# A hybrid encoder layer on eight cores: the middle stage moved in pieces between feed-forward matmuls, in 16 passes of 512 tokens

## The chip, the cores and the metric

The kernel runs on all eight cores of one Trainium2 chip. Each core takes one sequence of the batch (4096 tokens of 1024 channels, float32); the cores exchange nothing. The metric is device time of the slowest core in microseconds. Three runs of the kernel before gave 2711.78, 2720.96 and 2863.28 us, a median of 2720.96.

## What is computed

One encoder layer, on h of 4096 x 1024:

```
h = h + 0.5 * SwiGLU_1(RMSNorm(h))            # D_FF = 2816
u = RMSNorm(h) @ w_in                         # q 512 | k 128 | v 128 | pool channels 512
a = attention within +-128 tokens, 8 query heads over 2 key heads of 64,
    one sink logit per head in the denominator, rotary on 16 of 64 dims
p = (mean over 2/4/8/16 tokens - token) @ w_pool per group, * pool_scale
h = h + concat([a, p]) @ w_out
h = h + 0.5 * SwiGLU_2(RMSNorm(h))
out = RMSNorm_final(h)
```

SwiGLU(x) = (silu(x @ w_gate) * (x @ w_up)) @ w_down. Softmax runs over the keys of the query's own 128-token tile and its two neighbours. All weights arrive as float32.

## The kernel before

Tokens go in 32 tiles of 128. Matmuls are bfloat16; the residual h stays in SBUF in float32 (tile H, ten slots), and a token's row is one partition.

`order()` (L31) writes one list of steps by hand. Each engine's program walks through the whole list and issues only its own part of each step, so this list is the order of work on every engine; semaphores make an engine wait where another is not yet done. There are four passes of eight tiles. A pass has three stages, one after the other: the first feed-forward layer on its tiles (nine in pass 0, one tile ahead, since attention needs the next tile's keys), the middle stage tile by tile, and the second feed-forward layer. Between passes the finished tiles are normed, stored, and the next pass's x loaded into their slots and normed.

**Feed-forward** (`ffn_order`, L148): the 2816 hidden channels are 22 chunks of 128, in four blocks of 6, 6, 5 and 5. For a chunk and up to 512 tokens TensorE does eight gate matmuls (L396) and eight up matmuls (L400); ScalarE applies Silu out of PSUM (L559), VectorE multiplies by up into HID (L657). After a block come its down projections: per tile and half of the 1024 channels one matmul per chunk (L415), added to H by VectorE (L671). Gate and up use four PSUM banks, down two.

**Norm**: a "sq" step sums squares (on VectorE L638 or on ScalarE L533), "xn" makes the reciprocal root by Ln and Exp on ScalarE (L541, L545) and scales the row (L551), "flip" transposes it on TensorE (eight 128 x 128, L381), and VectorE multiplies by the gain on the way out (L650). use 0, 1, 2 and 3 are the norms before layer 1, the middle stage, layer 2 and the output.

**Middle stage**, per tile: projection (L427), rotary on VectorE (L686 to L694), head transposes (L435), then scores with keys on partitions: for each of two key heads and three key tiles one 512-column matmul over four query heads (L448), a mask added by a matmul with the identity (L451), Exp on ScalarE straight to bfloat16 (L585). The probabilities are thus already laid out for the product with V (L465), whose extra columns of ones, with a matmul for the sink (L467), give the denominator; ScalarE makes its reciprocal by Ln and Exp (L596, L599). Pooling is two groups of small matmuls (L484, L492), and the output projection L504.

**Transfers**: GpSimd issues the weight loads, which cast float32 to bfloat16 on the way (L738: 512 KB in SBUF for each chunk, four slots; L744: one block of down weights, one buffer), anew in each of the eight layer passes. It also multiplies the output by the final gain (L761). SP loads x (L774), after the store of the tile that held the slot has landed (L773), and stores the output (L782).

## Time and profile before

| | |
|---|---|
| median of three runs | 2720.96 us |
| profiled execution | 2718.18 us, span 2716.7 us on the slowest core |
| TensorE busy | 2409.6 us, 89% of the span |
| VectorE busy | 1026.2 us, 38% |
| ScalarE busy | 781.3 us, 29% |
| GpSimd busy | 206.5 us, 8% |
| moved by DMA | 181.10 MB at the destination; read from HBM 306.27 MB |

Busy time is a sum over the whole span. Matmuls are pipelined and their ends are modelled, so one matmul's busy time overlaps the next one's, and the distance from start to start is what a matmul costs. The page also gives the chain that ended last: followed back from the last instruction, at each step to what released it. The granted clock is the share of TensorE's full clock (2.4 GHz) that it had in a stretch; its two levels are 1.2 and 2.4 GHz.

### The profile page before, as it was taken

To read this page: it belongs to the slowest core of one execution; us is meant where nothing else is said; L and a number is where in the kernel's file an instruction comes from. 1 tells how busy PE (TensorE), PEld (TensorE's weight loads), DVE (VectorE), ACT (ScalarE), POOL (GpSimd) and SP (SyncE) were. 2 spreads that over 40 slices of the span, in tenths; PEclk is the share of its full clock that TensorE was granted. 3 is DMA by queue.
4 is the path that set the end of the run, shared out by engine and by line. 5 is a ranking of instruction groups with operands and counts; after the bars stand their busy time and mean duration, and the time that the engine had idled before them with its cause. 6 is when DMAs were issued, how large, how long until landed. Compare 5 with 4: busy or idle time off the path is not lost.

```text
span 2716.7 us, 35252 instructions; the slowest of 8 cores (2700.1 to 2716.7 us)
## 1 busy us (share of the span) xinstructions
PE 2409.6 (89%) x12076; PEld 1102.3 (41%) x12076; DVE 1026.2 (38%) x1635; ACT 781.3 (29%) x1536; POOL 206.5 (8%) x250
## 2 busy tenths in 40 slices
PE   4999888899779999899968999889995999888997
PEld 2444334344334434344423443434442444333443
DVE  3333355233423335523342333652334223552333
ACT  3111266211421027611151113651115111662103
POOL 0000000000210000000030000000003000000003
PEclk9999999899979999999988999999997999999999
DMA  5556200444554330044545442004444554004433
GB/s 133 85 90 107 53 1 1 70 70 67 120 116 78 59 59 1 1 70 70 87 125 99 70 70 47 1 1 72 83 80 131 88 89 80 1 1 71 70 59 89
DMA packets 61289, 181.10 MB, mean 67 GB/s; under 512 B 5056, under 2 KB 5184, under 8 KB 61120
## 3 DMA queue, kind: packets, MB, share of 16 engines
q0 software_dynamic: 51040, 144.23, 31.9%
q1 hardware_dynamic: 10080, 34.62, 4.0%
q8 instruction: 106, 1.74, 0.3%
q14 instruction: 63, 0.52, 0.1%
HBM read 306.27 MB, written 16.78 MB: 119 GB/s over the span
## 4 chain that ended last, share of the span: by engine, by line
PE 77%; ACT 6%; issue 6%; DMA 6%; DVE 4%; POOL 1%; SPq 0%; ACTq 0%; DVEq 0%; POOLq 0%
PE ps L396 23%; PE ps L400 22%; PE ps L415 21%; PE ps L504 5%; DMA out<-H 3%; PE ps L427 2%; PE pst L381 1%; DVE JUNK L638 1%; DMA H<-x 1%; ACT HID L585 1%; ACT RDEN L596 1%; DMA WGU<-wgu 1%; DVE XNT L650 1%; DVE HID L657 1%; PE ps L448 1%
## 5 line engine op out<-in xcount | busy, mean ns | idle before, releaser
L396 PE MATMUL ps<-XNT,WGU 128*128 128x512 bf16 (+2 forms) x2992 | 682.8, 372 | 5.0 <-DMA WGU<-wgu 3.0
L400 PE MATMUL ps<-XNT,WGU 128*128 128x512 bf16 (+2 forms) x2992 | 674.0, 368 | 0.0
L415 PE MATMUL ps<-WD,HID 128*128 128x512 bf16 x2816 | 623.1, 381 | 52.2 <-DVE HID L657 33.8
L559 ACT ACTIVATE SG<-ps 128x512 bf16<-128x512 f32 x374 | 214.0, 572 | 1484.1 <-PE ps L396 1484.0
L657 DVE TENSOR_TENSOR HID<-ps,SG 128x512 bf16<-128x512 f32 x374 | 246.8, 660 | 991.2 <-PE ps L400 983.0
L671 DVE SCALAR_TENSOR_TENSOR H<-ps,H 128x512 f32<-128x512 f32 x512 | 352.8, 691 | 292.9 <-PE ps L415 292.8
L415 PEld LDWEIGHTS ps<-WD,HID 128*128 128x128 bf16 x2816 | 259.6, 98 | 413.4 <-issue 140.0
L396 PEld LDWEIGHTS ps<-XNT,WGU 128*128 128x128 bf16 x2992 | 288.4, 99 | 337.5 <-issue 20.3
L400 PEld LDWEIGHTS ps<-XNT,WGU 128*128 128x128 bf16 x2992 | 288.1, 98 | 329.1 <-issue 11.2
L738 POOL DMA_DIRECT2D WGU<-wgu x172 | 92.1, 536 | 1911.8 <-PE ps L400 1905.6
L381 PE MATMUL pst<-IDB,XN 128*128 128x128 bf16 x768 | 73.1, 252 | 163.2 <-DVE XNT L650 103.7
L504 PE MATMUL ps<-WOUT,MIXT 128*128 128x512 bf16 x512 | 128.1, 407 | 41.7 <-DVE MIXT L712 41.7
L427 PE MATMUL ps<-WIN,XNTB 128*128 128x512 bf16 (+1 forms) x768 | 148.7, 351 | 8.6 <-DVE XNTB L650 8.6
L638 DVE SCALAR_TENSOR_TENSOR JUNK<-H 128x1024 bf16<-128x1024 f32 x83 | 116.6, 1405 | 68.6 <-DMA H<-x 66.1
L381 PEld LDWEIGHTS pst<-IDB,XN 128*128 128x128 bf16 x768 | 58.5, 113 | 180.8 <-issue 175.6
L551 ACT ACTIVATE XN<-H,ST 128x1024 bf16<-128x1024 f32 x96 | 110.2, 1148 | 15.1 <-ACT ST L545 1.7
L585 ACT ACTIVATE HID<-ps 128x512 bf16<-128x512 f32 x188 | 99.3, 597 | 50.6 <-PE ps L451 49.3
L427 PEld LDWEIGHTS ps<-WIN,XNTB 128*128 128x128 bf16 x768 | 75.0, 99 | 75.9 <-issue 16.2
L650 DVE TENSOR_TENSOR XNT<-pst,GFM 128x1024 bf16<-128x1024 bf16 x64 | 78.2, 1222 | 65.8 <-PE pst L381 65.6
L504 PEld LDWEIGHTS ps<-WOUT,MIXT 128*128 128x128 bf16 x512 | 51.2, 103 | 109.8 <-issue 63.9
L761 POOL TENSOR_TENSOR H<-H,GFIN 128x1024 f32<-128x1024 f32 x32 | 80.9, 2539 | 101.2 <-ACT H L618 101.2
L448 PE MATMUL ps<-QT,KT 64*128 64x512 bf16 x188 | 65.5, 403 | 8.9 <-ACT KT L579 8.9
(74 smaller groups left out, 973.8 us busy)
## 6 DMA issues: line engine op xcount, KB each, us to landing
WGU<-wgu POOLq DMA_DIRECT2D x176, 512.0 KB, 5.5
WD<-wd POOLq DMA_DIRECT2D x16, 1536.0 KB, 14.7
WD<-wd POOLq DMA_DIRECT2D x16, 1280.0 KB, 10.5
H<-x SPq DMA_DIRECT2D x32, 512.0 KB, 4.8
out<-H SPq DMA_DIRECT2D x32, 512.0 KB, 5.2
WIN<-win POOLq DMA_DIRECT2D x1, 2560.0 KB, 30.8
WOUT<-wout POOLq DMA_DIRECT2D x1, 2048.0 KB, 25.2
BPOOL<-bpool POOLq DMA_DIRECT2D x1, 640.0 KB, 16.1
```

Of the source, the lines that this page charges most:

```text
L381: i = e.transpose(out=PST[:, k, :], in_=XN[:, xs, k * 128:(k + 1) * 128], identity=IDB[:])
L396: i = e.matmul(out=PS[bg][:, 0:nn], lhsT=wv[:, 0, k, :], rhs=XNT[:, k, o:o + nn], start=(k == 0), stop=(k == 7))
L400: i = e.matmul(out=PS[bu][:, 0:nn], lhsT=wv[:, 1, k, :], rhs=XNT[:, k, o:o + nn], start=(k == 0), stop=(k == 7))
L415: i = e.matmul(out=PS[bk][:], lhsT=HID[:, ci, li * 128:(li + 1) * 128], rhs=WD[:, ci, nh * 512:(nh + 1) * 512], start=(ci == 0), stop=(ci ...
L427: i = e.matmul(out=PS[bk][:, 0:cn], lhsT=XNTB[:, t % 2, k, :], rhs=WIN[:, k, co:co + cn], start=(k == 0), stop=(k == 7))
L504: i = e.matmul(out=PS[bk][:], lhsT=MIXT[:, t % 2, c, :], rhs=WOUT[:, c, nh * 512:(nh + 1) * 512], start=(c == 0), stop=(c == 7))
L551: e.activation(out=XN[:, xs, :], in_=H[:, t % HS, :], func=AF.Copy, scale=stat(t, use, 3)).then_inc(normed, 1)
L559: e.activation(out=SG[:, k % 2, 0:nn], in_=PS[bank_of("gate", g, gi)][:, 0:nn], func=AF.Silu).then_inc(psum_free[bank_of("gate", g, gi)], 1)
L585: e.activation(out=PT[:, t % 2, kv, bi, :], in_=PS[bk][:], func=AF.Exp, scale=0.125).then_inc(psum_free[bk], 1)
L638: e.scalar_tensor_tensor(out=JUNK2[:], in0=H[:, t % HS, :], scalar=1.0, in1=H[:, t % HS, :], op0=ALU.mult, op1=ALU.mult, accum_out=stat(t, ...
L657: e.tensor_tensor(out=HID[:, ci, o:o + nn], in0=PS[bu][:, 0:nn], in1=SG[:, nth[("gu", g, gi)] % 2, 0:nn], op=ALU.mult).then_inc(psum_free[ ...
L671: e.scalar_tensor_tensor(out=H[:, t % HS, nh * 512:(nh + 1) * 512], in0=PS[bk][:], scalar=0.5, in1=H[:, t % HS, nh * 512:(nh + 1) * 512], ...
```

## The change

- **Passes**: 16 in place of eight layer passes. A pass is one layer on four tiles (five in the first, three in the last of layer 1), so 512 tokens and one gate group; layers alternate, layer 1 of the next four tiles before layer 2 of these.
- **Hosting**: `units(s)` lists a pass's matmul groups (gate, up, down). The middle stage of four tiles is cut into steps (`mid_steps`, `tail_steps`), each with a place counted in units, scaled so that they spread over the units of one layer-1 pass (the last four tiles: over layer 2's pass before last). Steps and units are merged by place. Norms of the next pass are placed in the same way. The down projections of a block come after the first chunk of the next block or pass.
- **PSUM**: four banks rotate over gate, up and down; four over all middle steps and flips.
- **Attention**: queries on partitions. One score matmul per head, 384 key columns; VectorE scales, adds the mask and takes the row's minimum of the negated scores; ScalarE exponentiates with that as bias and sums; VectorE divides. Then 24 transposes per tile ("turn") bring the keys onto partitions, with a ScalarE copy each eight, and V products go to the two halves of one bank.
- **SiLU** as tanh: ScalarE takes tanh(gate/2), VectorE makes (tanh + 1) * gate, and then the product with up; the factor 0.5 moves to the down add.
- **Norm**: all squares on ScalarE; the reciprocal root on GpSimd ("rstd": add, then power -0.5, on one element per partition); the final scaling in one VectorE instruction.
- **Weights**: pass 0 casts layer 1 as before, and SP writes each piece back to HBM in bfloat16; GpSimd casts layer 2 from HBM to HBM during pass 1 ("recast"). From then on SP loads bfloat16.
- **Queues**: output stores and x loads from tile 5 on are issued by GpSimd. H has nine slots; layer 1's norm reads x from a second small buffer (XS).

The core of the diff ("..." marks what is left out):

```diff
-NPASS = 4
-TPP = 8
-HS = 10
+HS = 9
...
+PASSES = [(0, 0)]
+for _g in range(7):
+    PASSES += [(0, _g + 1), (1, _g)]
+PASSES += [(1, 7)]
+NPASS = len(PASSES)
...
+def hosted(s):
+    layer, g = PASSES[s]
+    if layer == 0:
+        return g - 1 if g > 0 else None
+    return 7 if g == 6 else None
...
+def units(s):
+    out = []
+    for b, chunks in enumerate(BLOCKS):
+        for ci, c in enumerate(chunks):
+            for gi in range(len(pass_groups(s))):
+                out.append(("gate", s, c, gi))
+                out.append(("up", s, c, gi))
+            if ci == 0 and (b > 0 or s > 0):
+                ps, pb = (s, b - 1) if b > 0 else (s - 1, 3)
+                out += [("down", ps, pb, t, nh) for t in pass_tiles(ps) for nh in range(2)]
+    if s == NPASS - 1:
+        out += [("down", s, 3, t, nh) for t in pass_tiles(s) for nh in range(2)]
+    return out
...
+def norm_steps(t, use, at, lag=1.0):
+    return [(at, ("sq", t, use)), (at + lag, ("rstd", t, use)), (at + lag + 0.5, ("xn", t, use)),
+            (at + 2.5 * lag + 1.0, ("flip", t, use))]
...
+    for i, k in enumerate(tiles):
+        o = base + 18.0 * i
+        if k + 1 in proj:
+            out += proj_steps(k + 1, o)
+        if i > 0:
+            out += tail_steps(k - 1, o)
+        for c in range(4):
+            at = o + 7 + 2 * c
+            out += [(at, ("score", k, c)), (at + 0.9, ("exp", k, c))]
+        out += [(o + 14.6, ("prob", k))]
+        out += [(o + 10, ("pool_d", k)), (o + 15, ("pool_y", k))]
+        if k + 2 in proj:
+            out += norm_steps(k + 2, 1, o + 11.5)
+    out += tail_steps(tiles[-1], base + 18.0 * 4, short=True)
+    return out
...
+def tail_steps(k, o, short=False):
+    if short:
+        at = [0, 0.6, 1.2, 2.2, 4, 5, 6]
+    else:
+        at = [3, 5, 6, 8, 12, 14, 15.2]
+    out = [(o + at[j], ("turn", k, j)) for j in range(len(block_of(k)))]
+    out += [(o + at[3], ("attn", k)), (o + at[4], ("out", k, 0)), (o + at[5], ("out", k, 1))]
+    out += norm_steps(k, 2, o + at[6], 0.7 if short else 1.0)
+    return out
...
+            if u[0] == "up" and u[3] == len(pass_groups(s)) - 1:
+                places.append((x + 0.1, ("load_gu", s * NCH + u[2] + 4)))
+            if u[0] == "down" and u[3] == pass_tiles(u[1])[-1] and u[4] == 1:
+                places.append((x + 0.1, ("load_wd", u[1] * 4 + u[2] + 1)))
+            if u[0] == "down" and u[2] == 3 and u[4] == 1 and PASSES[u[1]][0] == 1:
+                t = u[3]
+                places += [(x + 0.5, ("sq", t, 3)), (x + 1.0, ("rstd", t, 3)), (x + 1.1, ("final", t)),
+                           (x + 1.5, ("store", t))]
+                if t + HS < NT:
+                    places.append((x + 3, ("load_h", t + HS)))
...
+        if s == 1:
+            for k in range(26):
+                c = k * 17 // 26
+                places.append((fills.index(("up", s, c, 0)) + 0.2 + 0.01 * k, ("recast", k, c)))
+        p = hosted(s)
+        if p is not None:
+            steps = mid_steps(p, 1 <= p <= 6)
+            last = max(x for x, _ in steps)
+            first = 0.0 if 1 <= p <= 6 else 4.5
+            scale = (len(fills) - 2.0 - first) / last
+            places += [(first + x * scale, st) for x, st in steps]
...
+                elif kind == "score":
+                    _, t, c = s
+                    js = block_of(t)
+                    if c == 0:
+                        e.wait_ge(*free("heads", js[-1]))
+                    for kv in range(2):
+                        e.wait_ge(*turns_before(*s, kv))
+                        k0 = js[0] % 4
+                        i = e.matmul(out=PS[bank(*s, kv)][:, 0:128 * len(js)],
+                                     lhsT=QT[kv * 64:(kv + 1) * 64, t % 2, c, :],
+                                     rhs=KT[kv * 64:(kv + 1) * 64, k0:k0 + len(js), :], start=True, stop=True)
...
+                elif kind == "turn":
...
+                    for h in range(8):
+                        i = e.transpose(out=to[:, h * 128:(h + 1) * 128], in_=P[:, h, k0:k0 + 128],
+                                        identity=IDB[:])
+                    i.then_inc(psum_full[bank(*s)], 1)
...
+                    e.activation(out=TH[:, k % 2, 0:nn], in_=PS[bank(*s)][:, 0:nn], func=AF.Tanh,
+                                 scale=0.5).then_inc(tanh_done, 1)
...
+                            e.wait_ge(exp_done, k - 7)
+                        e.wait_ge(*full(*s, kv))
+                        e.scalar_tensor_tensor(out=SC[:, h, 384 - n:384], in0=PS[bank(*s, kv)][:, 0:n], scalar=-0.125,
+                                               in1=MASK[:, m0:m0 + n], op0=ALU.mult,
+                                               op1=ALU.add).then_inc(psum_free[bank(*s, kv)], 1)
+                    for kv in range(2):
+                        e.wait_ge(*free(*s, kv))
+                    e.tensor_reduce(out=NM[:, t % 2, c:8:4], in_=SC[:, c:8:4, 384 - n:385], axis=AX.X,
+                                    op=ALU.min).then_inc(least_done, 1)
...
+                elif kind == "prob":
...
+                    e.wait_ge(exp_done, 2 * nth("score", t, 3))
+                    e.reciprocal(out=RD[:, t % 2, :], in_=DEN[:, t % 2, :]).then_inc(rden_done, 1)
+                    e.wait_ge(rden_done, nth(*s))
+                    for h in range(8):
+                        i = e.tensor_scalar(out=P[:, h, 384 - n:384], in0=P[:, h, 384 - n:384], scalar1=RD[:, t % 2, h:h + 1],
+                                            scalar2=None, op0=ALU.mult)
+                    i.then_inc(prob_done, 1)
...
+                if kind == "up":
...
+                    k = nth(*g) - 1
+                    e.wait_ge(tanh_done, k + 1)
+                    e.scalar_tensor_tensor(out=SG[:, k % 2, 0:nn], in0=TH[:, k % 2, 0:nn], scalar=1.0,
+                                           in1=PS[bank(*g)][:, 0:nn], op0=ALU.add,
+                                           op1=ALU.mult).then_inc(psum_free[bank(*g)], 1)
+                    e.wait_ge(*free(*g))
+                    e.wait_ge(*full(*s))
+                    e.tensor_tensor(out=HID[:, hid_slot(ps, c), o:o + nn], in0=PS[bank(*s)][:, 0:nn],
+                                    in1=SG[:, k % 2, 0:nn], op=ALU.mult).then_inc(psum_free[bank(*s)], 1)
...
+                elif kind == "final":
+                    t = s[1]
+                    e.wait_ge(rooted, nth("rstd", t, 3))
+                    e.scalar_tensor_tensor(out=H[:, t % HS, :], in0=H[:, t % HS, :], scalar=RS[:, 3, t:t + 1],
+                                           in1=GFIN[:], op0=ALU.mult, op1=ALU.mult).then_inc(final_done, 1)
...
+                elif kind == "recast":
+                    k = s[1]
+                    e.wait_ge(*full(*last_up(NCH + s[2])))
+                    if k < NCH:
+                        if k >= 2:
+                            e.wait_ge(gu_recast[k % 2], 16 * (k // 2))
...
+                elif kind == "rstd":
+                    _, t, use = s
+                    e.wait_ge(summed, nth("sq", t, use))
+                    e.tensor_scalar(out=SS[:, use, t:t + 1], in0=SS[:, use, t:t + 1], scalar1=1e-6, scalar2=None,
+                                    op0=ALU.add).then_inc(eased, 1)
+                    e.wait_ge(eased, nth(*s))
+                    e.tensor_tensor(out=RS[:, use, t:t + 1], in0=SS[:, use, t:t + 1], in1=POWER[:],
+                                    op=ALU.pow).then_inc(rooted, 1)
...
+                elif kind == "load_h" and s[1] >= 5:
+                    t = s[1]
+                    if t >= HS:
+                        e.wait_ge(out_stored[t % HS], 16 * (t // HS))
+                    e.dma_start(out=H[:, t % HS, :], in_=x_d[t * 128:(t + 1) * 128, :]).then_inc(h_in[t % HS], 16)
+                elif kind == "store":
+                    t = s[1]
+                    e.wait_ge(final_done, nth("final", t))
+                    e.dma_start(out=out_d[t * 128:(t + 1) * 128, :], in_=H[:, t % HS, :]).then_inc(out_stored[t % HS], 16)
...
+                if kind == "load_gu":
+                    n = s[1]
+                    if n < NCH:
+                        e.wait_ge(*gu_ready(n))
+                        e.dma_start(out=wgu_b[0][n], in_=WGU[:, n % 4, :]).then_inc(gu_kept[n % 4], 16)
+                    elif n < NPASS * NCH:
+                        layer, c = PASSES[n // NCH][0], n % NCH
...
+                        e.dma_start(out=WGU[:, n % 4, :], in_=wgu_b[layer][c]).then_inc(gu_in[n % 4], 16)
...
```

## Rows read from the trace of the kernel before

**Rows 1.** The page: busy us by engine; the chain that ended last, by engine.

```profile
PE 2409.6 (89%) x12076; PEld 1102.3 (41%) x12076; DVE 1026.2 (38%) x1635; ACT 781.3 (29%) x1536; POOL 206.5 (8%) x250
PE 77%; ACT 6%; issue 6%; DMA 6%; DVE 4%; POOL 1%; SPq 0%; ACTq 0%; DVEq 0%; POOLq 0%
```

**Rows 2.** Windows: middle stages, feed-forward stretches, then start, seams and tail, each summed.

```profile
core 2: us, PE busy (x) PEld busy (x) DVE busy (x) ACT busy (x) POOL busy (x), PEclk, DMA share, GB/s
314.00:491.00 177.00, 141.30 (x814) 66.01 (x812) 89.31 (x176) 103.32 (x230) 0.00 (x0) 0.92 0.00 1
1007.00:1160.00 153.00, 127.19 (x755) 59.98 (x753) 83.11 (x162) 99.02 (x217) 0.00 (x0) 0.96 0.00 1
...
sum 638.50, PE 523.36 PEld 244.38 DVE 335.28 ACT 394.65 POOL 0.00; mean PE 130.84 PEld 61.09 DVE 83.82 ACT 98.66 POOL 0.00
...
1160.00:1388.00 228.00, 222.99 (x1024) 98.51 (x1022) 71.32 (x103) 33.05 (x54) 17.74 (x27) 0.99 0.45 77
...
sum 1866.90, PE 1822.17 PEld 820.90 DVE 592.64 ACT 267.19 POOL 138.05; mean PE 227.77 PEld 102.61 DVE 74.08 ACT 33.40 POOL 17.26
...
0.00:46.60 46.60, 9.10 (x73) 7.17 (x74) 17.34 (x25) 21.59 (x39) 3.05 (x9) 1.00 0.74 181
...
1388.00:1441.00 53.00, 17.01 (x102) 9.74 (x101) 24.46 (x29) 30.43 (x57) 17.35 (x8) 0.64 0.52 159
...
sum 211.30, PE 64.09 PEld 37.04 DVE 98.29 ACT 119.46 POOL 68.46; mean PE 12.82 PEld 7.41 DVE 19.66 ACT 23.89 POOL 13.69
```

**Rows 3.** Chain that ended last, in order of time: start us, us, what.

```profile
532.84 1.74 PE ps L400 x8
535.68 20.88 PE ps L415 x96
```

**Rows 4.** Timeline of TensorE in a middle stage: start us, us, instructions, idle before.

```profile
1026.34 4.49 PE L427 MATMUL ps<-WIN,XNTB 128*128 128x512 bf16 x24
1030.67 3.62 PE L504 MATMUL ps<-WOUT,MIXT 128*128 128x512 bf16 x16
1034.12 0.44 PE L435 MATMUL pst<-IDB,U 128*128 128x128 bf16 x5
...
1039.23 0.61 PE L381 MATMUL pst<-IDB,XN 128*128 128x128 bf16 x8
1039.68 0.81 PE L465 MATMUL ps<-HID,VAUG 128*128 128x512 bf16 x3
...
1047.94 3.61 PE L504 MATMUL ps<-WOUT,MIXT 128*128 128x512 bf16 x16 [1.41 <-DVE MIXT L712]
```

**Rows 5.** Groups by line and shape: busy us, mean ns; idle before, releaser.

```profile
L657 DVE TENSOR_TENSOR HID<-ps,SG 128x512 bf16<-128x512 f32 x330 | 228.1, 691 | 944.4 <-PE ps L400 936.2 <-ACT SG L559 8.2
L657 DVE TENSOR_TENSOR HID<-ps,SG 128x384 bf16<-128x384 f32 x22 | 12.3, 557 | 42.0 <-PE ps L400 42.0
L650 DVE TENSOR_TENSOR XNT<-pst,GFM 128x1024 bf16<-128x1024 bf16 x64 | 78.2, 1222 | 65.8 <-PE pst L381 65.6
L559 ACT ACTIVATE SG<-ps 128x512 bf16<-128x512 f32 x330 | 197.1, 597 | 1396.7 <-PE ps L396 1396.6
L551 ACT ACTIVATE XN<-H,ST 128x1024 bf16<-128x1024 f32 x96 | 110.2, 1148 | 15.1 <-ACT ST L545 1.7
L761 POOL TENSOR_TENSOR H<-H,GFIN 128x1024 f32<-128x1024 f32 x32 | 80.9, 2539 | 101.2 <-ACT H L618 101.2
```

**Rows 6.** The page's DMA queues: packets, MB, share of 16 engines.

```profile
q0 software_dynamic: 51040, 144.23, 31.9%
q1 hardware_dynamic: 10080, 34.62, 4.0%
```

**Rows 7.** Timeline of SP's queue at the second seam: start us, us, issue.

```profile
1391.68 0.39 SPq L782 DMA_DIRECT2D out<-H  x1
1397.51 0.33 SPq L774 DMA_DIRECT2D H<-x  x1
```

**Rows 8.** The page: group of all flips, busy us, mean ns.

```profile
L381 PE MATMUL pst<-IDB,XN 128*128 128x128 bf16 x768 | 73.1, 252 | 163.2 <-DVE XNT L650 103.7
```

More of the change, by code:

```diff
@@ new lines, in norm_steps, with proj_steps, mid_steps @@
+def norm_steps(t, use, at, lag=1.0):
+    return [(at, ("sq", t, use)), (at + lag, ("rstd", t, use)), (at + lag + 0.5, ("xn", t, use)),
+            (at + 2.5 * lag + 1.0, ("flip", t, use))]
+def proj_steps(t, at):
+    return [(at, ("proj", t, 0)), (at + 1, ("proj", t, 1)), (at + 2, ("proj", t, 2)), (at + 4, ("heads", t))]
+def mid_steps(g, ahead):
+    tiles = mid_tiles(g)
+    proj = first_tiles(g) if g < 7 else [29, 30, 31]
+    out = []
+    base = 0.0
+    if not ahead:
+        for t in proj[:2] if g == 0 else proj[:1]:
+            out += norm_steps(t, 1, base)
+            base += 3.0
+    if g == 0:
+        out += proj_steps(0, base)
+        base += 5.0
+    base += 1.0
+    for i, k in enumerate(tiles):
[13 more added lines that the diff above has]
+    return out
@@ L237, in squares_on_dve @@
-    def squares_on_dve(t, use):
-        if use == 0:
-            return t % 2 == 0
-        if use == 1:
-            return t > 2 and t % TPP not in (1, 2)
-        if use == 2:
-            return t % TPP != TPP - 1
-        return t % 2 == 1
-    sq_n = {}
-    for s in STEPS:
-        if s[0] == "sq" and squares_on_dve(s[1], s[2]):
-            sq_n[(s[1], s[2])] = len(sq_n) + 1
-        if s[0] == "final" and squares_on_dve(s[1], 3):
-            sq_n[(s[1], 3)] = len(sq_n) + 1
+        if kind in ("gate", "up", "down"):
+            bank = ffn_turns % 4
+            ffn_turns += 1
+            turn[s] = (bank, taken[bank])
+            taken[bank] += 1
+        elif kind == "score":
+            for kv in range(2):
+                bank = 4 + mid_turns % 4
+                mid_turns += 1
+                turn[s + (kv,)] = (bank, taken[bank])
+                taken[bank] += 1
+        elif kind in ("flip", "proj", "heads", "turn", "attn", "pool_d", "pool_y", "out"):
+            bank = 4 + mid_turns % 4
+            mid_turns += 1
+            turn[s] = (bank, taken[bank])
+            taken[bank] += 1
@@ L253, in build_program @@
+        count(kind, s)
+    xn_flips = [("flip",) + s[1:] for s in STEPS if s[0] == "xn"]
+    gates = [s for s in STEPS if s[0] == "gate"]
+    xs_tiles = [s[1] for s in STEPS if s[0] == "load_xs"]
     nc = bass.Bass("TRN2", target_bir_lowering=False)
@@ L342, in full @@
[L342 removed]
+            return psum_full[turn[key][0]], turn[key][1] + 1
         def free(*key):
[L345 to L364 removed]
@@ new lines, in hid_slot, with first_pass_of, second_pass_of, rows_ready @@
+        def hid_slot(s, c):
+            return gu_number(s, c) % HIDS
+        def first_pass_of(t):
+            return PASSES.index((0, 0 if t < 5 else (t - 1) // 4))
+        def second_pass_of(t):
+            return PASSES.index((1, t // 4))
+        def rows_ready(t, use):
+            if use == 0:
+                return h_ready(t) if t < HS else (xs_in[xs_tiles.index(t) % 2], 16 * (xs_tiles.index(t) // 2 + 1))
+            if use == 1:
+                return free("down", first_pass_of(t), 3, t, 1)
+            if use == 2:
+                return free("out", t, 1)
+            return free("down", second_pass_of(t), 3, t, 1)
@@ L370, in tensor_program, with rows, flip_to, psb @@
+        def rows(t, use):
+            return XS[:, xs_tiles.index(t) % 2, :] if use == 0 and t >= HS else H[:, t % HS, :]
+        def flip_to(t, use):
+            if use == 1:
+                return XNTB[:, t % 2, :, :]
+            s = first_pass_of(t) if use == 0 else second_pass_of(t)
+            li = pass_tiles(s).index(t)
+            return XNT[s % 2][:, :, li * 128:(li + 1) * 128]
+        def psb(*key):
+            return PS[bank(*key)][:].bitcast(BF16)
         def tensor_program(e):
+            e.wait_ge(id_in, 16)
@@ L508, in h_done @@
[L508 to L527 removed]
+                    _, t, nh = s
@@ new lines, in tensor_program @@
+                    if nh == 0:
+                        if t == 0:
+                            e.wait_ge(wout_in, 16)
+                        e.wait_ge(*free("attn", t))
+                        e.wait_ge(*free("pool_y", t))
+                    e.wait_ge(*turns_before(*s))
+                    for c in range(8):
+                        i = e.matmul(out=PS[bank(*s)][:], lhsT=MIXT[:, t % 2, c, :],
+                                     rhs=WOUT[:, c, nh * 512:(nh + 1) * 512], start=(c == 0), stop=(c == 7))
```

1120 lines of the change are left out of this document (462 added, 658 removed).

## Prediction, made before the change was run

> **What bounds the kernel now.** I read the page's busy table and its chain of waits first, then busy time by stage, and then single stretches. TensorE is busy 89% of the 2716.7 us span, and the chain that ends last runs 77% on it [rows 1]. That mean hides three kinds of stretch, and the windows part them [rows 2]. The eight feed-forward stretches take 1866.9 us, with TensorE busy in 1822.2 of them at a granted clock of 0.99: little is to be had there. The four middle stages take 638.5 us; TensorE is busy in 523.4 and the clock is granted at 0.92 to 0.96. The start, the three seams between passes and the tail take 211.3 us, with TensorE busy in 64.1, and at a seam the granted clock is 0.64. So about 115 + 147 us are TensorE waits, and they lie where the change moves work. The profiled execution took 2718.18 us, 1.5 above its span and 0.1% below the median of 2720.96; I sum the span.
>
> **TensorE's work afterwards.** Prices are start-to-start distances at the full clock, since a busy time overlaps the next instruction's.
> - Feed-forward: eight 512-column matmuls take 1.74 us, six for the down projection 20.88/16 = 1.305 us [rows 3]. Gate and up stream 2 layers x 22 chunks x 16 x 4096 columns = 2,883,584 columns, 704 groups of eight: 1222 us. The 2816 down matmuls at 0.2175 take 612. Sum 1834 us, the same columns as now.
> - Middle, per 128-token tile [rows 4]: projection 4.33 us (1026.34 to 1030.67; regrouped, same columns); output 3.45; eight transposes 0.45 (1039.23 to 1039.68), so 0.056 each. Three flips 1.35, five head transposes 0.28, 16 small pooling matmuls at 0.056 0.90. New: scores as eight 384-column matmuls, 3072 columns, 1.30; 24 transposes of probabilities ("turn") 1.35; six 512-column products with V 1.30. Removed: the mask, sink-row and old score matmuls. Sum 14.26 us against the period of 17.3 now (1030.67 to 1047.94), x32 = 456 us.
>
> Together 2290 us. The two score matmuls of a pair lie on different halves of the rows, and the V products on different halves of the columns. No row shows such pairs; I take no gain, and at best half of 1.30 + 1.30 us, 42 us in all.
>
> By the Trainium skill (TensorE: Matmul & The Clock Gate, Part 4: PE-mode transpose) a transpose costs some 275 ns inside a kernel, and by that price the 752 turns would add 207 us, not 42. Row 1039.23 has eight of them issued in 0.45 us, so it disagrees.
>
> **Who else must keep up.** In a pass that hosts a middle stage TensorE needs 114.6 + 4 x 13.8 = 170 us (the use-0 flip falls in other passes). VectorE [rows 5]: 44 gate/up instructions (the second is the new tanh form of SiLU) and 32 down adds at 0.69 make 52 us; 32 scores at 0.557 make 18; 16 row minima of 770 elements lie between 0.69 and 1.22, say 0.95, 15; 32 scalings of probabilities between 0.1 and 0.557, 3 to 18; eight flips and four finals at 1.22, 15; the rest 15. Sum 118 to 133 us. ScalarE: 22 tanh at 0.60, 20 row-wide squares and copies and 12 turn copies of 1024 elements at 1.15, 32 exps and 24 smaller copies at about 0.6: 84 us. Both fit beside 170 us; squares leave VectorE, table loads go; nothing is saved by that, as neither is the bound.
>
> **Weights.** Each pass streams 11.5 + 5.8 = 17.3 MB of bfloat16, now through SP's queue. That queue moved 34.62 MB in 4.0% of the span, 319 GB/s when busy; GpSimd's casting queue 144.23 MB in 31.9%, 166 GB/s [rows 6]. A feed-forward pass of 115 us needs 151 GB/s: hidden, and without that cover a pass would take what the queue takes. The 26 loads of a pass stand alone on SP after pass 0, so nothing else waits behind them.
> - Pass 0 must cast everything as it goes: 18 more gate/up chunks and four down blocks (15.2 MB), constants 5.6 MB, 125 us; and on the other queue write the copy back (17.3 MB), x and tables, 63 us. 188 us on shared engines against 132 us of TensorE: +50, as the last of it may spill over. Bounds: 0 if the queues overlap freely, +75 if TensorE also falls to its 1.2 GHz level between chunks.
> - Pass 1 recasts layer 2: 104 us beside its own 54, in 170: +10. DRAM to DRAM is in no row. Bounds 0 and +40: GpSimd waits for the copy before last ahead of the next rstd.
>
> **Start, tail, seams.** Start: 5 tiles of x (2.6 MB, 8 us), four casts (2.1 MB, 12.6 us), one norm and flip: gate at 28 us, not 46.6 (the first edge window of [rows 2]). Tail: a last tile's down add, norm, scaling and a store of some 5 us: 12. The seams go: down projections follow the next chunk, and norms of the next pass are placed 15 units apart.
>
> **The wait I expect to be new.** Now SP issues a store, waits for it to land and only then loads x into the slot: 1391.68 to 1397.51, 5.8 us [rows 7]. The change keeps that wait but moves it to GpSimd, where the next tile's rstd stands behind it: load_h of tile t has place x+3, the rstd of t+1 place (x+2)+1, and the load comes first. VectorE stands in "final" until that rstd comes, and behind it are the down adds and gate products that free TensorE's four banks. One round: 5.8 + 0.3 issue + 0.5 for two GpSimd instructions on one element (between nothing and twice 2.5, its 1024-wide product) + 1.22 = 8 us. Four rounds run 28 us after the first down projection; TensorE without stall would do ten units meanwhile, 6 x 1.09 + 4 x 1.74 + 2.6 of middle work = 16 us. Loss 12 us in each of the six passes that load tiles 9 to 31: 72 us. Bounds 0 (other loads or banks cover it) and 20 each, 120.
>
> **Small hand-offs.** The middle stages idle TensorE 115 us now, 3.6 per tile, at 17.3 us a tile. Afterwards a tile has some 36 us, so I take a third, 1.2 us, 40 in all; bounds 0 and 115.
>
> **Sum:** 28 + 2290 + 50 + 10 + 72 + 40 + 12 = 2502 us; with the 1.5 above the span **2504 us**, 8% below now.
>
> **Rivals.**
> - *Nothing waits*: the banks cover the store rounds and pass 0 keeps up. 28 + 2290 + 12 + 20 = 2350, and 2308 with paired matmuls. For: the engines' loads. Against: the same store-to-load order sets the seams now. 15%.
> - *Fine interleaving stalls TensorE*: it runs strictly in order, and some 700 middle steps each wait for another engine. At the 3.6 us per tile of now and locks at 120: 2502 + 75 + 48 = 2625, up to 2720. 16%.
> - *Transposes don't overlap*: each turn then costs its own duration, 0.252 us as the mean of the flips now [rows 8], in place of 0.056: 752 x 0.196 = 147, 2649 us. Against: the eight of 1039.23 overlap. 3%. By the figure of the Trainium skill given above it would be 2667 us.
> - *Slower, by the clock*: without the middle stages and seams TensorE never rests, on all eight cores, and is granted less throughout. At 0.80, midway between a seam's 0.64 and a middle stage's 0.96, 2290/0.80 + 40 = 2902 us; it decides from a mean of 2290/2732 = 0.84 down. Against: stretches of 228 us at 98% busy are granted 0.99 now. 5%. The Trainium skill (the same page, Part 1: The HAM clock gate) tells one to budget 13/16 of the clock for dense matmul on all cores, which would give 2858 us; the feed-forward row, at 0.99, disagrees with it.
>
> **How the numbers follow.** The forecast, 2440 to 2580, has 58%; 3% is left for what I don't see, counted slower. The bounds of the parts run from 2308 to 2750; 2370 to 2660 leaves out about a tenth on each side. A measurement of this kernel tells 2%, some 54 us, from no change. Faster: 58 + 15 + 12 of the second rival's 16 = 85%. Same: its other 4 and the transposes' 3, which 18 us more carry past that line = 7%. Slower: 8%.
>
> **What would show it.** Right: no stretch with a clock near 0.64 after the start; feed-forward groups still 1.74 us; "store" to "load_h" some 6 us on GpSimd with an rstd behind, and VectorE's longest waits in "final" on it; pass 0 near 180 us with gates waiting for WGU. Wrong: turns above 0.1 us each, gates waiting for weights after pass 2, or VectorE above 75% busy.

## The result and the profile after

The changed kernel takes 2620.7 us (median; 2619.5 to 2622.9) against 2720.96 before: ratio 0.965, 95% interval 0.962 to 0.968, so 3.5% faster. Ratios compare only executions in the faster of the chip's two states (2716.4 us before), and where a median below takes in a slow execution, the median of the fast ones alone is up to 2.4 us lower. I forecast 2504, 117 us less. The sign is right, but under half of the gain came: 2620.7 lies outside 2440 to 2580, to which I gave 58%, and inside the wide range of 2370 to 2660 only. The page of the changed kernel, which answers [rows 1] and [rows 6]:

```profile
span 2619.3 us, 39272 instructions; the slowest of 8 cores (2587.4 to 2619.3 us)
PE 2337.9 (89%) x12708; PEld 1133.9 (43%) x12708; DVE 1380.9 (53%) x2381; ACT 805.9 (31%) x1541; POOL 185.5 (7%) x401
...
PEclk8878799998999989999999989999899999999998
DMA  9988879644325432354324443254423543333442
...
q1 hardware_dynamic: 98352, 280.28, 33.1%
q0 software_dynamic: 21504, 83.24, 16.0%
...
PE 73%; DMA 14%; DVE 4%; issue 4%; POOL 2%; ACT 2%; another core or an unknown queue 0%; SPq 0%; DVEq 0%; POOLq 0%; ACTq 0%
PE ps L430 40%; PE ps L442 19%; PE ps L465 5%; PE ps L551 4%; DMA out<-H 3%; DMA wgu2b<-wgu 3%; DMA WGU<-wgu 3%; DMA WGU<-wgu1b 2%; PE ps L499 2%; PE ps L453 1%; DMA H<-x 1%; DMA wgu1b<-WGU 1%; DVE H L731 1%; POOL RS L782 1%; PE ps L487 1%
```

VectorE at 53% and ScalarE at 31% are not the bound by their load. The DMA row is at 7 to 9 in the first seven slices, and PEclk shows 7 and 8 in five of them. The chain gives 14% to DMA, most of it under three names: stores (out<-H), the recast (wgu2b<-wgu) and weight loads. So the windows were cut by pass, at the first matmul of each. Rows: start of the kernel, pass 0, pass 1, one plain pass (2), one hosted pass (3), the last pass, the end.

```profile
core 6: us, PE busy (x) PEld busy (x) DVE busy (x) ACT busy (x) POOL busy (x), PEclk, DMA share, GB/s
0.00:31.10 31.10, 4.87 (x41) 3.95 (x42) 4.96 (x5) 12.33 (x16) 7.93 (x21) 1.00 0.92 220
31.10:242.50 211.40, 145.06 (x908) 90.91 (x907) 69.69 (x124) 27.77 (x56) 21.13 (x38) 0.84 0.97 190
242.50:487.30 244.80, 188.60 (x1021) 88.16 (x1022) 111.44 (x217) 76.79 (x155) 21.43 (x45) 0.88 0.83 147
487.30:603.50 116.20, 116.20 (x569) 53.91 (x568) 58.38 (x82) 23.83 (x37) 5.66 (x13) 1.00 0.50 163
603.50:793.50 190.00, 174.29 (x982) 83.23 (x981) 114.07 (x211) 76.68 (x153) 14.41 (x31) 0.96 0.35 117
2464.50:2585.00 120.50, 114.71 (x529) 51.30 (x527) 57.67 (x81) 17.51 (x30) 5.65 (x12) 1.00 0.44 149
2585.00:2619.30 34.30, 8.90 (x40) 3.77 (x40) 10.21 (x12) 4.60 (x8) 5.65 (x12) 0.66 0.15 62
```

Read against [rows 2]: a plain pass is TensorE and nothing else, 116.20 busy of 116.20 at a granted clock of 1.00; all six of its kind take 115.7 to 116.2. The seams are gone. Pass 0 took 211 us where I had 132 + 50 = 182, pass 1 245 where I had 170 + 10 + 5 = 185 (the 5 are hand-offs). Those two hold 89 of the 117 us. Their DMA shares are 0.97 and 0.83, the highest after the start. The other 28 lie in the start (31 against 28) and behind pass 1, where the ring of stores and loads and the finals (both below) cost more than the sum had. What stood still in pass 1 (waiter, what it waits for: us, times, longest):

```profile
POOL wgu2b L771 <- DMA wgu2b<-wgu: 87.6, 14, 11.4
...
PE ps L430 <- DMA WGU<-wgu1b: 42.1, 7, 12.6
ACT XN L580 <- POOL RS L782: 40.1, 7, 20.1
...
PE ps L453 <- ACT XN L580: 22.2, 5, 18.8
```

and its DMA (busy share in 40 slices of the pass; queue: packets, MB, share; then issue, KB, median us to landing; last, the first recast after the three neighbouring slices at 0):

```profile
DMA  5940997999899000897999996299887996989775
...
q0 software_dynamic: 1136, 17.83, 57.2%
q1 hardware_dynamic: 6210, 17.86, 25.6%
...
wgu2b<-wgu POOLq DMA_DIRECT2D x22, 512.0 KB, 11.9
WGU<-wgu1b SPq DMA_DIRECT2D x18, 512.0 KB, 21.9
...
342.02 1.06 POOL L771 DMA_DIRECT2D wgu2b<-wgu  x2 [21.60 <-PE ps L430]
```

57.2% of 245 us is 140 us for the recast, 127 GB/s, where I had priced 104; pass 1's own loads took 63 where I had 54. Two readings fit these rows. *Queue order*: GpSimd waits 87.6 us for recasts to land and rstds stand behind these waits (ACT XN waits 40.1 us for POOL RS, and TensorE's flips 22.2 us for XN). *Bytes*: 203 us of transfers beside 170 of TensorE, so TensorE's own weights come late (42.1 us of waits).

The third place was foreseen. GpSimd around the first down projections of pass 3 in the changed kernel (start, duration, line, what; in brackets the idle time before and what ended it):

```profile
616.26 0.57 POOL L782 TENSOR_TENSOR RS<-SS,POWER 128x1 f32<-128x1 f32 x1
618.82 0.63 POOL L798 DMA_DIRECT2D out<-H  x1 [1.99 <-DVE H L731]
622.37 0.53 POOL L794 DMA_DIRECT2D H<-x  x1 [2.92 <-DMA out<-H]
622.97 0.22 POOL L779 TENSOR_SCALAR SS<-SS 128x1 f32<-128x1 f32 x1
623.34 0.57 POOL L782 TENSOR_TENSOR RS<-SS,POWER 128x1 f32<-128x1 f32 x1
625.89 0.62 POOL L798 DMA_DIRECT2D out<-H  x1 [1.98 <-DVE H L731]
631.86 0.54 POOL L794 DMA_DIRECT2D H<-x  x1 [5.35 <-DMA out<-H]
```

This is the ring of the forecast: store, wait for it, load, and only then the next tile's rstd, which releases the final that its store waits for. A round is 7.07 us (618.82 to 625.89), the next 9.5.

### The profile page after: what moved, and what is told of

Its sections match the earlier page's. It is cut to its first block, busy times and chain, and to the rows that moved or that the text cites. A ratio compares the mean times of both kernels' runs of the same rounds, so it can differ in the third digit from the quotient of the medians.

```text
span 2619.3 us, 39272 instructions; the slowest of 8 cores (2587.4 to 2619.3 us)
## 1 busy us (share of the span) xinstructions
PE 2337.9 (89%) x12708; PEld 1133.9 (43%) x12708; DVE 1380.9 (53%) x2381; ACT 805.9 (31%) x1541; POOL 185.5 (7%) x401
## 4 chain that ended last, share of the span: by engine, by line
PE 73%; DMA 14%; DVE 4%; issue 4%; POOL 2%; ACT 2%; another core or an unknown queue 0%; SPq 0%; DVEq 0%; POOLq 0%; ACTq 0%
PE ps L430 40%; PE ps L442 19%; PE ps L465 5%; PE ps L551 4%; DMA out<-H 3%; DMA wgu2b<-wgu 3%; DMA WGU<-wgu 3%; DMA WGU<-wgu1b 2%; PE ps L499 2%; PE ps L453 1%; DMA H<-x 1%; DMA wgu1b<-WGU 1%; DVE H L731 1%; POOL RS L782 1%; PE ps L487 1%
## 5 line engine op out<-in xcount | busy, mean ns | idle before, releaser
L430 PE MATMUL ps<-XNT,WGU 128*128 128x512 bf16 (+2 forms) x5984 | 1314.6, 376 | 82.8 <-DMA WGU<-wgu1b 42.1
L565 ACT ACTIVATE TH<-ps 128x512 f32<-128x512 f32 (+1 forms) x374 | 213.1, 570 | 1077.0 <-PE ps L430 1076.8
L643 DVE SCALAR_TENSOR_TENSOR SG<-TH,ps 128x512 bf16<-128x512 f32 (+1 forms) x374 | 244.7, 654 | 527.1 <-ACT TH L565 526.0
L648 DVE TENSOR_TENSOR HID<-ps,SG 128x512 bf16<-128x512 f32 (+1 forms) x374 | 247.0, 660 | 179.6 <-PE ps L430 162.3
L610 ACT ACTIVATE P<-SC,NM 128x385 bf16<-128x385 f32 (+1 forms) x256 | 154.1, 604 | 207.1 <-DVE NM L705 206.4
L465 PE MATMUL ps<-WIN,XNTB 128*128 128x288 bf16 (+2 forms) x768 | 153.6, 344 | 15.4 <-DVE XNTB L665 15.4
L572 ACT ACTIVATE JUNK<-H 128x1024 bf16<-128x1024 f32 x105 | 110.5, 1052 | 173.6 <-DVE H L660 122.2
L700 DVE SCALAR_TENSOR_TENSOR SC<-ps,MASK 128x384 f32<-128x384 f32 (+1 forms) x256 | 127.7, 541 | 26.4 <-PE ps L487 26.2
L705 DVE TENSOR_REDUCE NM<-SC 128x2 f32<-128x770 f32 (+1 forms) x128 | 120.3, 940 | 13.5 <-DVE SC L700 0.5
L580 ACT ACTIVATE XN<-H,RS 128x1024 bf16<-128x1024 f32 x73 | 83.5, 1143 | 106.2 <-POOL RS L782 106.0
L615 ACT ACTIVATE PT<-ps 128x1024 bf16<-128x1024 bf16 x94 | 94.5, 1022 | 34.3 <-PE ps L499 34.0
```

The lines of the kernel that those rows point to most:

```text
L430: i = e.matmul(out=PS[bank(*s)][:, 0:nn], lhsT=w[:, 0 if kind == "gate" else 1, k, :], rhs=XNT[ps % 2][:, k, o:o + nn], start=(k == 0), st ...
L465: i = e.matmul(out=PS[bank(*s)][:, 0:nn], lhsT=XNTB[:, t % 2, k, :], rhs=WIN[:, k, o:o + nn], start=(k == 0), stop=(k == 7))
L565: e.activation(out=TH[:, k % 2, 0:nn], in_=PS[bank(*s)][:, 0:nn], func=AF.Tanh, scale=0.5).then_inc(tanh_done, 1)
L610: e.activation(out=P[:, h, 384 - n:385], in_=SC[:, h, 384 - n:385], func=AF.Exp, scale=-1.0, bias=NM[:, t % 2, h:h + 1], accum_out=DEN[:, ...
L643: e.scalar_tensor_tensor(out=SG[:, k % 2, 0:nn], in0=TH[:, k % 2, 0:nn], scalar=1.0, in1=PS[bank(*g)][:, 0:nn], op0=ALU.add, op1=ALU.mult) ...
L648: e.tensor_tensor(out=HID[:, hid_slot(ps, c), o:o + nn], in0=PS[bank(*s)][:, 0:nn], in1=SG[:, k % 2, 0:nn], op=ALU.mult).then_inc(psum_fre ...
```

## The experiments

The first four start from the changed kernel, the next four from the one with the late final, the last three from the one with later copies. Pass lengths are those of the slowest core, from first matmul to first matmul.

**Recast with semaphores of its own** (own_sems)

```
...
-                        if k >= 2:
-                            e.wait_ge(gu_recast[k % 2], 16 * (k // 2))
-                        e.dma_start(out=wgu_b[1][k], in_=wgu_d[1][k]).then_inc(gu_recast[k % 2], 16)
+                        e.dma_start(out=wgu_b[1][k], in_=wgu_d[1][k]).then_inc(gu_recast[k], 16)
...
```

> Each of the 22 gate/up recasts of pass 1 has a semaphore of its own, so that GpSimd no longer waits for the landing of the recast before last; pace and bytes of the recast stay. Changed kernel: pass 1 (first matmul of pass 1 to first of pass 2) 244.8 us, whole kernel 2621. Theory A, 'queue order': pass 1 is long because GpSimd, in order, stands before a recast until an earlier one has landed, and the rstds (and with them the norms and flips) stand behind it. Then pass 1 falls to about 190 us and the kernel to 2566. Theory B, 'bytes': pass 1 is long because the recast takes more of the DMA engines' time than I assumed (203 us of work in the pass, at a mean share of 0.83). Then pass 1 stays at 225 to 245 us and the kernel at 2600 to 2621, with the DMA share above 0.85.

Measured 2628.9 us, ratio 0.970 (0.963 to 0.977), no gain. Pass 1 of this kernel (waits, then a DMA issue):

```profile
PE ps L430 <- DMA WGU<-wgu1b: 66.2, 6, 18.7
...
PE ps L453 <- ACT XN L580: 2.4, 4, 1.2
...
WGU<-wgu1b SPq DMA_DIRECT2D x18, 512.0 KB, 34.4
```

GpSimd no longer waits for recasts, but pass 1 is 249 us, and TensorE's own weights now land after 34.4 us instead of 21.9: the recasts crowd them sooner. The queue order was real, as TensorE's waits for norms fall from 22.2 to 2.4 us; but its waits for weights grow from 42.1 to 66.2, so taking the order away gains nothing. Queue order falls as what sets the length; bytes stays, though pass 1 and the kernel lie 4 and 8 us above the ranges that I gave it, and the DMA share is 0.83, not above 0.85.

**No recast** (no_recast)

```
...
-                places.append((fills.index(("up", s, c, 0)) + 0.2 + 0.01 * k, ("recast", k, c)))
...
-                        e.dma_start(out=WGU[:, n % 4, :], in_=wgu_b[layer][c]).then_inc(gu_in[n % 4], 16)
+                        e.dma_start(out=WGU[:, n % 4, :], in_=wgu_b[0][c]).then_inc(gu_in[n % 4], 16)
...
-                    kept = wd_b[layer][rs, :].rearrange("(c p) n -> p c n", p=128)
+                    kept = wd_b[0][rs, :].rearrange("(c p) n -> p c n", p=128)
...
```

> The recast of layer 2's weights is left out, and layer 2 reads layer 1's bfloat16 copy: its products are taken with the wrong weights, everything else is as in the changed kernel. Whatever the mechanism, if the recast is the cause, pass 1 falls from 244.8 to 175 to 190 us and the kernel from 2621 to 2551 to 2566. Rival C, 'late loads': pass 1's own bfloat16 loads are late by themselves, since they follow pass 0's write-back. Then pass 1 stays above 215 us. Step 1's term for the recast was 10 us: by that the kernel would be 2611.

Measured 2562.4 us, ratio 0.944 (0.943 to 0.946): 58 us less. Pass 1:

```profile
240.50:425.40 184.90, 178.20 (x1021) 85.87 (x1022) 111.25 (x217) 76.90 (x155) 8.39 (x19) 0.98 0.31 101
```

184.9 us is pass 1 without the recast, so the recast cost 60 us there. TensorE is busy 178.2 us at a clock of 0.98, against 188.6 at 0.88 for the same instructions: some 10 of the 60 are the lower granted clock, 50 are idle time. Pass 1's own loads take 54 us of the DMA engines here, as priced; beside the recast they took 63.

**load_h later** (late_load_h)

```
-                    places.append((x + 3, ("load_h", t + HS)))
+                    places.append((x + 8, ("load_h", t + HS)))
```

> One place in the order: load_h of tile t+9 from x+3 to x+8, so that no rstd stands behind its wait for the store. The prediction's lock (12 us in each of six passes): passes 3, 5, 7, 9, 11 fall from 188 to 191 us to 176 to 179, pass 13 as well, and the kernel from 2621 to about 2549 (2545 to 2570). Rival: the lock is only the last visible of several waits; VectorE's final then waits for the next link (square, rstd, final in turn: a round of 4.4 us, as in the last pass, where there is no load), and the gain is 2 to 5 us per pass, the kernel 2590 to 2610.

Measured 2546.8 us, ratio 0.938 (0.936 to 0.940): 74 us from one number. Hosted passes fall from 188 to 191 us to 175.1, pass 13 from 167.7 to 162.7.

**final and store later too** (late_final)

```
-                places += [(x + 0.5, ("sq", t, 3)), (x + 1.0, ("rstd", t, 3)), (x + 1.1, ("final", t)),
-                           (x + 1.5, ("store", t))]
+                places += [(x + 0.5, ("sq", t, 3)), (x + 1.0, ("rstd", t, 3)), (x + 3.6, ("final", t)),
+                           (x + 3.9, ("store", t))]
...
-                    places.append((x + 3, ("load_h", t + HS)))
+                    places.append((x + 10, ("load_h", t + HS)))
```

> final moved from x+1.1 to x+3.6, store from x+1.5 to x+3.9, load_h from x+3 to x+10: VectorE meets the scaling of a tile only after the down adds of the next, and GpSimd the load only when the store has landed. Both locks gone: six passes 12 to 14 us shorter each, pass 15 and the tail some 10 us shorter: 2621 - 75 - 10 = 2536 us (2525 to 2560). If the final adds nothing beside the load_h, the same as with the late load_h alone.

Measured 2513.7 us, ratio 0.926 (0.924 to 0.928): 107 us less than the changed kernel, 22 more than expected (2513.7 is 11 below the range), and 33 less than with the late load alone. In the changed kernel's last pass, where nothing is loaded, VectorE shows the round that remains:

```profile
2590.80 1.28 DVE L731 SCALAR_TENSOR_TENSOR H<-H,RS,GFIN 128x1024 f32<-128x1024 f32 x1 [1.44 <-POOL RS L782]
...
2595.21 1.28 DVE L731 SCALAR_TENSOR_TENSOR H<-H,RS,GFIN 128x1024 f32<-128x1024 f32 x1 [1.92 <-POOL RS L782]
```

Finals 4.4 us apart: VectorE holds the next tile's down adds back behind a final that waits for square and rstd. With the final two and a half units later pass 15 falls from 154.8 to 144.2 us, pass 13 from 162.7 to 156.2, hosted passes from 175.1 to 172.2.

**Recast in two halves** (split_recast)

```
+CAST, KEEP = {0}, {0}
+RECAST = {1: [*range(0, 11), 22, 23], 3: [*range(11, 22), 24, 25]}
...
+def gu_cast_here(n):
+    s, c = divmod(n, NCH)
+    return s in CAST or (PASSES[s][0] == 1 and made(c) >= s)
```

CAST names the passes that cast all their weights from float32, KEEP those that write the result back, RECAST the pieces (0 to 21 gate/up chunks, 22 to 25 down blocks) recast in a pass; made(c) is the pass in which piece c is recast, and a layer 2 pass up to that one casts it.

> From the kernel with the late final (2513.7 us; pass 0 211, pass 1 246, then 116 and 172 in turn). The recast is the same bytes, but one half of it (11 gate/up chunks, two down blocks) is made in pass 1 and the other in pass 3; the half that pass 2 lacks is cast by GpSimd's queue from the float32 weights. By bytes: the recast took some 138 us of engine time and pass 1's own loads some 61, so pass 1 now holds 61 + 69 = 130 us beside 172 of TensorE and ends after 172 to 185; pass 2 holds some 86 beside 116, pass 3 130 beside 172. Kernel 2514 - 64 = 2450 (2445 to 2475). If instead each recast delays what is behind it on GpSimd whatever the load, pass 1 and pass 3 are each some 37 us over 172, and the kernel stays at 2505 to 2525.

Measured 2455.3 us, ratio 0.904 (0.902 to 0.906). Passes 1, 2 and 3:

```profile
239.60:424.40 184.80, 177.71 (x1021) 85.78 (x1022) 111.32 (x217) 76.99 (x155) 15.24 (x32) 0.99 0.69 147
424.40:544.80 120.40, 118.25 (x570) 54.17 (x568) 58.39 (x82) 23.86 (x37) 13.43 (x26) 0.99 0.69 154
544.80:720.00 175.20, 168.97 (x982) 81.39 (x981) 113.35 (x211) 76.52 (x153) 21.90 (x44) 1.00 0.78 177
```

Pass 1 is 184.8, what it is with no recast at all; pass 2 pays 4 us for its casts and pass 3 another 3: half of the bytes costs next to nothing where the whole costs 60. So the cost goes with what the pass has to move in all, and is not a price per recast.

**Copies later** (keep_later)

```
+CAST, KEEP = {0, 1, 2}, {1}
+RECAST = {3: [*range(0, 11), 22, 23], 5: [*range(11, 22), 24, 25]}
```

> From the kernel with the late final. Pass 0 casts without writing anything back; pass 1 casts layer 1's weights again and writes them back; pass 2 casts all of layer 2's; the recast of layer 2 is made in halves in passes 3 and 5. By bytes, with the casting queue's 153 us in pass 0 and the write-back's some 50: pass 0 falls from 211 to 155 to 170, pass 1 holds 167 beside 172 and takes 175 to 200, pass 2 holds some 116 beside 116 and takes 116 to 135, passes 3 and 5 stay at 172 to 180. Kernel 2414 (2395 to 2450). If pass 0 is long because WIN and WOUT stand ahead of weights in the casting queue, it stays above 190.

Measured 2436.3 us, ratio 0.897 (0.896 to 0.899): the fastest here, inside the expected 2395 to 2450 but 22 above the 2414 that I expected. Passes 0, 1 and 2 each lie near the top of their range. Passes 0, 1 and 2:

```profile
32.30:199.50 167.20, 142.94 (x909) 90.41 (x907) 69.66 (x124) 27.88 (x56) 23.06 (x42) 0.92 0.89 143
199.50:397.80 198.30, 179.85 (x1021) 86.83 (x1022) 111.64 (x217) 76.46 (x155) 23.46 (x44) 0.97 0.83 178
397.80:528.90 131.10, 120.21 (x569) 54.52 (x568) 58.38 (x82) 24.06 (x37) 19.94 (x37) 0.97 0.82 151
```

Pass 0 without its write-back is 44 us shorter, near the 52 us that queue q1 took there (24.4% of 211).

**No copies** (cast_always)

```
+CAST, KEEP = set(range(NPASS)), set()
+RECAST = {}
```

> From the kernel with the late final. No bfloat16 copy at all: every pass casts its weights from float32 on GpSimd's queue, with no write-back and no recast. 17.3 MB at the some 150 GB/s that this queue reached in pass 0 are 116 us of engine time, against 116 us of TensorE in a plain pass and 172 in a hosted one. If that rate holds: pass 0 about 160, pass 1 about 175, plain passes 116 to 130, kernel 2400 to 2480. Rival: with all eight cores reading twice the bytes all the time the queue's rate falls below 130 GB/s, plain passes take 135 to 155, and the kernel 2540 to 2650.

Measured 2513.7 us, ratio 0.926 (0.924 to 0.928), between the two expectations. A plain pass (4), its window and its casting queue:

```profile
698.20:824.50 126.30, 119.55 (x570) 54.24 (x569) 58.69 (x82) 24.17 (x37) 21.72 (x41) 0.97 0.86 152
...
q0 software_dynamic: 6545, 19.14, 85.3%
```

19.14 MB in 108 us are 178 GB/s, better than in pass 0, but at a share of 0.84 to 0.87 the plain passes 4 to 12 lose 7 to 10 us, and the hosted ones, 3 to 11, lose 7 to 9. The copy pays, by way of the passes that read it (2436 us with it).

**Constants in pieces** (pieces)

```
...
+                        e.dma_start(out=to[:, k, :], in_=frm[k * 128:(k + 1) * 128, :]).then_inc(name, 16)
...
```

> From the kernel with the late final. WIN and WOUT are loaded in eight pieces each, six units apart over pass 0, in place of one transfer each (37.1 and 30.6 us to landing, with the next gate/up chunks queued behind). If pass 0's excess over my 182 us is that order in the queue, pass 0 falls from 211 to 175 to 185 and the kernel to 2480 to 2488. If it is bytes (DMA share 0.97 over the pass), pass 0 stays at 203 to 212 and the kernel at 2505 to 2514.

Measured 2516.6 us, ratio 0.926 (0.923 to 0.929), no change; pass 0 is 207 us at a DMA share of 1.00. So the two largest constants (WIN, WOUT), with gate/up chunks queued behind them, are not why pass 0 is long.

**Middle steps bunched** (bunched)

```
-            scale = (len(fills) - 2.0 - first) / last
+            first = first + 8.0
+            scale = 1.0 / last
```

> From the kernel with the late final and the later copies (2436 us). The same instructions, but the steps of a hosted middle stage stand all together after the tenth unit of their pass instead of spread over the whole pass; their own order stays. Tells what the placing between feed-forward matmuls is worth by itself. A hosted pass is now 172 us, 116 of feed-forward and 14.0 per tile. VectorE alone has some 17 us of work per tile (8 scores at 0.54, 4 minima at 0.94, 8 scalings at 0.32, flips, rotation, output adds), so a bunched tile takes at least 17 us, and with the chain score, minimum, exp, scaling, turn, product, output 20 to 30: hosted passes 196 to 236 us, kernel 2630 to 2950. Rival: the engines overlap from tile to tile in any order, 14 to 16 us per tile: 2436 to 2500.

Measured 3012.8 us, ratio 1.109 (1.107 to 1.111): 577 us more, 63 beyond the top of what I expected. Passes 3 and 7, then two products with V in pass 3:

```profile
608.90:884.40 275.50, 198.21 (x982) 92.69 (x981) 116.47 (x211) 76.23 (x153) 22.25 (x44) 0.83 0.50 114
1383.50:1614.10 230.60, 185.61 (x981) 90.37 (x980) 116.84 (x211) 76.22 (x153) 15.53 (x31) 0.90 0.28 96
...
652.58 1.42 PE L537 MATMUL ps<-PT,V 128*64 128x512 bf16 x6 [1.53 <-ACT PT L641]
...
679.75 1.29 PE L537 MATMUL ps<-PT,V 128*64 128x512 bf16 x6 [1.50 <-ACT PT L641]
```

A tile takes 27.2 us (from one product with V to the next) instead of 14.0, inside what I expected. Passes 7, 9 and 11, which have no copies to make, take 231 to 233 us, inside the expected 196 to 236; passes 1, 3 and 5, which share their time with the copies, take 266 to 276, and in pass 3 TensorE waits 28.3 us for weights. So bunching also upsets the transfers, which I had not counted. Nor was the clock in my expectation: in pass 3 it is granted at 0.83, and the same matmuls are busy 198.2 us instead of 168.6. Unspread, the new middle stage makes the kernel slower than before the change; the gain depends on the placing.

**Score pairs on the same rows** (unpaired)

```
-                                     lhsT=QT[kv * 64:(kv + 1) * 64, t % 2, c, :],
-                                     rhs=KT[kv * 64:(kv + 1) * 64, k0:k0 + len(js), :], start=True, stop=True)
+                                     lhsT=QT[0:64, t % 2, c, :],
+                                     rhs=KT[0:64, k0:k0 + len(js), :], start=True, stop=True)
```

> From the same kernel. Both score matmuls of a pair read rows 0 to 63 of queries and keys, so that they can't lie on different halves of the rows; the second half of the heads gets the first half's scores (wrong values). In the traces the two of a pair start 3 ns apart, two in 0.34 us; step 1 took no gain from pairs, and 42 us at best for scores and products with V together. If a pair runs at once, 128 pairs cost 0.16 us more each, 21 us: 2457 (2450 to 2462). If the starts are only the record's and the array works them off one after the other, no change: 2436.

Measured 2448.6 us, ratio 0.901 (0.900 to 0.903): 12 us more. In its trace the two of a pair start 173 ns apart, with separate halves 3 ns. So pairs do run at once. 0.17 us for each of 128 would be 22 us, and the time is just below the expected 2450 to 2462; in a hosted pass (7) TensorE is busy 170.8 us instead of 168.4, but the pass takes 173.9 instead of 172.2, so part of the price falls into time in which TensorE waits anyway. Where the rest went stays open. TensorE in a hosted pass of the changed kernel:

```profile
665.25 0.61 PE L499 MATMUL ps<-IDB,P 128*128 128x128 bf16 x8
673.00 0.34 PE L487 MATMUL ps<-KT,QT 64*128 64x384 bf16 x2
674.67 0.84 PE L511 MATMUL ps<-PT,V 128*64 128x512 bf16 x6
```

Two scores in 0.34 us and six products with V in 0.84, not 1.30.

**Write-back spread too** (spread_keep)

```
+CAST, KEEP = {0, 1, 2}, {1: [*range(0, 11), 22, 23], 3: [*range(11, 22), 24, 25]}
+RECAST = {3: [*range(0, 11)], 5: [*range(11, 22), 22, 23, 24, 25]}
```

> From the same kernel: the write-back of layer 1's copy is split too, 11 chunks and two down blocks in pass 1, the rest in pass 3 (which casts them), and the recast of layer 2 gets 11 chunks in pass 3 and the rest in pass 5. Pass 1 is now 198 us with some 167 us of DMA work beside 172 of TensorE; half a write-back, 25 us, goes to pass 3. By bytes pass 1 falls to 182 to 188, pass 3 stays below 178: kernel 2420 to 2428. If pass 1's 198 is set by something else than bytes, 2436.

Measured 2486.2 us, ratio 0.914 (0.913 to 0.916): 50 us slower, a miss. Pass 1 falls only to 195.3 at a DMA share of 0.70; its waits on TensorE are now 13.5 us for norms (ACT XN) and 0.2 for weights. So what is left of pass 1 above 185 is not late weights. GpSimd and TensorE around the longest of these waits:

```profile
256.51 0.53 POOL L781 DMA_DIRECT2D WGU<-wgu  x1 [15.47 <-DMA wgu1b<-WGU]
258.53 0.22 POOL L816 TENSOR_SCALAR SS<-SS 128x1 f32<-128x1 f32 x1
260.95 1.01 PE L487 MATMUL ps<-IDB,XN 128*128 128x128 bf16 x8 [9.34 <-ACT XN L614]
```

A cast into a weight slot waits 15.5 us on GpSimd until the slot has been written back, a rstd stands behind it, and TensorE waits 9.3 us for that norm. It is the queue order again, here between write-back and rstd; keep_later has the same 15 us wait there, and no run takes it out. Passes 3, 4 and 5 grow from 173, 116.5 and 173 to:

```profile
526.10:712.40 186.30, 170.95 (x981) 82.30 (x980) 114.67 (x212) 76.36 (x153) 28.54 (x55) 0.97 0.89 193
712.40:839.90 127.50, 119.42 (x569) 54.15 (x570) 57.53 (x80) 24.06 (x37) 15.22 (x28) 0.97 0.75 153
839.90:1040.60 200.70, 172.08 (x982) 82.43 (x981) 113.14 (x211) 76.33 (x153) 23.32 (x46) 0.94 0.83 168
```

In pass 5 TensorE waits 21.8 us for WGU<-wgu1b beside the recasts, as in pass 1 of the changed kernel, with some 167 us of transfers beside 172 of TensorE (a share of 0.83 of 200.7).

## Why the prediction was right or wrong

**The step that failed: pass 1, recast +10.** It cost 60 (245 against 184.9 in no_recast), outside even its bounds of 0 and +40. The other 10 by which pass 1 exceeds the sum are there without a recast: 184.9 against 175, and TensorE waits 11.4 us for weights in no_recast's pass 1. The term was mis-sized in two ways. The price came from the casting queue's mean, 166 GB/s [rows 6], for a transfer from DRAM to DRAM that no row showed: it ran at 127, 140 us instead of 104. And 104 + 54 = 158 in 170 was taken as fitting. With the measured 140 + 63 = 203 it doesn't, by 33 us beside 170. Beyond that the engines did not run throughout (a share of 0.83, with slices at 0 above), which makes 203 into 245: recasts are placed behind TensorE's own chunks, and TensorE in turn waits for weights and norms. In the three neighbouring slices at 0 (322 to 340 us) GpSimd waits for an up matmul, just after TensorE had waited 18.8 us for a norm behind the recasts. That such circles explain all of the 42 is argued from the trace, and no run shows it. The upper bound looked at the one wait I could name (GpSimd before the next rstd), and that one cost TensorE at most 22 us; own_sems took it away without gain.

**Pass 0, +50.** It cost 79 (211 against 132), 4 above its upper bound: the casting queue took 152 us, not 125, since it moved 22.91 MB, not 20.8 (x of four tiles goes over it too), at 150 GB/s, not 166; the other queue took 52, not 63. 204 us of work at a share of 0.97 is 211. Mechanism right, price too low; pieces (207 us) and keep_later (44 us less without the write-back) bear out that the bytes set it.

**The lock, 72.** It was there where the prediction had put it, with rounds of 7.1 to 9.5 us against 8, and cost 74 by the run that takes it out. **Behind it**, not in the sum: finals that hold the down adds back, 33 us by late_final, 11 of them in pass 15 and the end. The tail of 12 was 25 (last matmul at 2594.1, end at 2619.3).

**TensorE's work.** A plain pass measured 116.2 against 114.6 and four flips, 116.4. A hosted pass without locks is 56.0 us more, 14.0 per tile, where I had 13.8 + 1.2. That sum is near partly by luck, for two misses that cancel in part: pairs run at once, so scores and products take 1.3 us less per tile, and what then remains for hand-offs, by difference, is 1.5, not 1.2.

**Rivals.** *Transposes don't overlap* and *Slower by the clock* did not happen. Eight turns stand in 0.61 us above. By the Trainium skill's figure of some 275 ns for one (TensorE: Matmul & The Clock Gate, Part 4: PE-mode transpose) eight would take an estimated 2.2 us; this trace disagrees. Plain passes hold a granted clock of 1.00 with TensorE busy throughout, and take 116.2 us. By the Trainium skill's advice to budget 13/16 of the clock (TensorE: Matmul & The Clock Gate, Part 1: The HAM clock gate) a plain pass would take an estimated 143 us; this trace disagrees. *Fine interleaving stalls TensorE* gave 2625, close to the measured time by accident: hand-offs are 1.5 us per tile, not 3.6. *Nothing waits*, at 2350, is what the kernel comes nearer to as the waits are taken out: 2436.
